# The first loads of a fused attention, pooling and LayerNorm layer in another order, and a scratch buffer shared

## The chip, the cores and the metric

The kernel runs on 8 cores of one Trainium2 chip. Each core has TensorE (PE, matrix products), VectorE (DVE, elementwise work), ScalarE (ACT, activation functions), GpSimd (POOL) and SyncE (SP), which run at their own pace and wait for one another by semaphores, and 16 DMA engines that serve the queues of all of them. The batch of 32 sequences is split: every core does four, with nothing exchanged. The metric is the time on the device, in microseconds (us), of the slowest core; less is better.

## The reference

One decoder layer with two token mixers side by side. For each sequence of 2048 tokens, 1024 features each:

```
h = x @ w_in                       # 1024 -> 2368 columns
x_q, x_kv, k_rope_raw, gate_a, u_pool, gate_b = split(h)     # 512,256,64,512,512,512
# mixer A: four heads of latent attention
q  = rms_norm(x_q)  * q_norm_g  @ w_uq      # per head 128 plain + 64 rotary columns
kv = rms_norm(x_kv) * kv_norm_g @ w_ukv     # per head 128 key + 128 value columns
o  = softmax(causal(q k^T * 192**-0.5)) v   # rotary part from cos/sin(positions)
y_a = o * silu(gate_a)
# mixer B: four channel groups, trailing windows of 2, 4, 8, 16 tokens
y_b = ((window_mean(u_pool) - u_pool) @ pool_w[g]) * pool_scale * silu(gate_b)
out = layer_norm(alpha * x + concat(y_a, y_b) @ w_out) * ln_g + ln_b
```

Inputs and output are float32; the kernel multiplies in bfloat16.

## The kernel before, in words

All weights stay in SBUF. The work goes in 16 token groups of 512 tokens, four for each of the four sequences. The program is one list, written out in order; each engine does its own instructions strictly in that order. A small tracker sets the waits: every buffer has a name, and an instruction that reads or writes a name waits for its last writer, one that writes also for its readers. This holds for loads too. A load that writes a name which an earlier load wrote waits, on the queue that issues it, until the earlier one has landed. `cols`, `poolc`, `lng_bc` and `lnb_bc` all carry the name "consts" (lines 215 to 219); `gq`, `gkv` and `pscale` all carry "constg" (lines 222 to 228). A reader of such a name waits for the last load that wrote it.

**Setup.** SP issues the small constants, then the first positions (`build_table`, line 271), then in `prep_weights` the norm gains and the weights `w_uq`, `w_ukv`, `pool_w` as float32 into space that the keys and values will use later (`Vaug`, `Kn`, `kdup` serve as staging). GpSimd issues on its own queue, with a cast to bfloat16, the first x tiles (`xbf`), `w_in` in six pieces in the order kr, u, ga, gb, xq, xkv, the next x tiles and `w_out`. In setup VectorE makes the rotary table's argument from the positions (L274 to L282), copies the transposed x out of PSUM (L340), makes the rotated columns of `w_in` (L295, L298), and turns the staged weights into bfloat16 with the norm gains multiplied in (L302 to L322). Only then come its instructions of the first group.

**A token group.** TensorE projects the transposed x with w_in (L360), 128 columns by 512 tokens to a chunk: four chunks for the pooling channels (evicted by ScalarE into `ubuf`), eight for the gates, four of x_q, two of x_kv, and last the rotary key chunk kr. VectorE makes the window sums by doubling steps between the two halves of `pws` (L380, L390). It multiplies the kr chunk by the table (L456), moves and adds the halves (L458, L459) and copies the result (L461). Then come the query projection (L486, evicted by L490 and L493), the key and value projections (L501, L510), pooling's small product (L517, L519), the residual x loads and the next group's table, attention (L559, L562, the exponential L568, L537), the transposes of the next x (L337), the output projection (L595), LayerNorm (L599 to L626, the last two with `lng_bc` and `lnb_bc`) and the stores.

In the projections the PSUM banks 0, 1, 5, 6 and 7 go round; a product waits for the eviction of what its bank held before. `scrX` is a float32 buffer of 128 x 512; `posi` is the same memory read as int32, so the positions load carries the name "scrX" and waits on SP for the previous group's L456 to L459.

```
dma(SP, d_c, lng_bc[:], ln_g[0:1, :].broadcast_to([128, 1024]), writes=[bf("consts")])
...
def prep_weights():
    load_slow_consts()          # gq, gkv, pscale, each waits for the one before
    dma(SP, d_st1, stg_uq, ..., writes=[bf("Vstage")])
```

Of the kernel before, what the change touches and what calls it, by code (L numbers as in the profile page):

```python
# [8 lines left out]
I32 = mybir.dt.int32  # L9
# [98 lines left out]
def build_nc(nseq=NSEQ):  # L108
# [22 lines left out]
    with ExitStack() as es:  # L131
        def sb(name, shape, dt):
            return es.enter_context(nc.sbuf_tensor(name, list(shape), dt))
# [53 lines left out]
        scrX = sb("scrX", [128, TG], F32)  # L187
        posi = scrX[:].bitcast(I32)
# [29 lines left out]
        dma(SP, d_c, lng_bc[:], ln_g[0:1, :].broadcast_to([128, 1024]), writes=[bf("consts")])  # L218
        dma(SP, d_c, lnb_bc[:], ln_b[0:1, :].broadcast_to([128, 1024]), writes=[bf("consts")])
# [51 lines left out]
        def build_table(si, tg):  # L271
            tok0 = tg * TG
            dma(SP, pos_sem, posi[:], positions[si:si + 1, tok0:tok0 + TG].broadcast_to([128, TG]), writes=[bf("scrX")])
            op(DVE, lambda: nc.vector.tensor_copy(out=tabu[:], in_=posi[:]), reads=[bf("scrX")], writes=[bf("tabu")])  # L274
# [3 lines left out]
            op(DVE, lambda: nc.vector.tensor_copy(out=posi[:], in_=tabu[:]), reads=[bf("tabu")], writes=[bf("scrX")])  # L278
            op(DVE, lambda: nc.vector.tensor_copy(out=tabT[:], in_=posi[:]), reads=[bf("scrX")], writes=[bf("tabT")])
# [10 lines left out]
        def prep_weights():  # L290
            load_slow_consts()
            dma(SP, d_st1, stg_uq, w_uq.rearrange("(kc p) c -> p kc c", p=128), writes=[bf("Vstage")])
            dma(SP, d_st2, stg_ukv, w_ukv.rearrange("(kc p) c -> p kc c", p=128), writes=[bf("Kstage")])
            dma(SP, d_st3, stg_pw, pool_w.rearrange("g c d -> c g d"), writes=[bf("kdstage")])
            op(DVE, lambda: nc.vector.tensor_scalar(out=w_in_bf[:, :, C_ROT:C_ROT + 32], in0=w_in_bf[:, :, C_KR + 32:C_KR + 64],  # L295
# [56 lines left out]
        for si in range(nseq):  # L352
            for tg in range(NTG):
# [90 lines left out]
                for c in range(2):  # L444
# [239 lines left out]
```

How the kernel before makes its waits and increments, by code:

```python
def _wait_deps(E, reads, writes):  # L57
    deps = []
    for b in reads:
        if b.w is not None:
            deps.append(b.w)
    for b in writes:
        if b.w is not None:
            deps.append(b.w)
        deps.extend(b.r.values())
    for t in deps:
        if t.eng is E and E.is_pe:
            continue
        if E.seen.get(t.key, 0) >= t.val:
            continue
        E.h.wait_ge(t.sem, t.val)
        E.seen[t.key] = t.val
# [12 lines left out]
def op(E, fn, reads=(), writes=(), inc=True):  # L85
    _wait_deps(E, reads, writes)
    ins = fn()
    if inc:
        E.n += 1
        ins.then_inc(E.sem, 1)
        tok = Tok(E.sem, E.name, E.n, E)
    else:
# [15 lines left out]
def build_nc(nseq=NSEQ):  # L108
# [514 lines left out]
                       reads=[bf(f"xres{xs}"), bf(f"mvb{xs}"), bf(f"mvc{xs}")], writes=[bf(f"xres{xs}")])  # L623
                    op(DVE, lambda xs=xs: nc.vector.tensor_tensor(out=xres[:, xs, :], in0=xres[:, xs, :], in1=lng_bc[:], op=ALU.mult),
                       reads=[bf(f"xres{xs}"), bf("consts")], writes=[bf(f"xres{xs}")])
                    op(DVE, lambda xs=xs: nc.vector.tensor_tensor(out=xres[:, xs, :], in0=xres[:, xs, :], in1=lnb_bc[:], op=ALU.add),
                       reads=[bf(f"xres{xs}"), bf("consts")], writes=[bf(f"xres{xs}")])
                    dma(SP, st_sem[xs], out[si, t0:t0 + 128, :], xres[:, xs, :], reads=[bf(f"xres{xs}")])
        while tail_pending:
            tail_pending.pop(0)()
        for xs in range(4):
            nc.sync.wait_ge(st_sem[xs].sem, st_sem[xs].n)
    return nc
```

## Time and profile before

| | us |
|---|---|
| median of 2 runs | 1593.44 (1589.94 and 1596.93) |
| the profiled execution | 1589.42 |
| its span on the slowest core, core 7 | 1588.4 |
| the shortest span of a core, core 3 | 1580.6 |
| busy on core 7: TensorE, VectorE, ScalarE, GpSimd | 1446.7, 1016.6, 735.9, 41.7 |

The span is counted from a core's first instruction to its last; the time of an execution is a little longer. Busy times are sums over an engine's instructions. A busy TensorE says nothing of its clock, which the profile gives apart as the granted clock: 1.00 is its upper level, 2.4 GHz, 0.50 its lower, 1.2 GHz, and a mean between them is a mixture. Of the 16 DMA engines a window's view shows how many packets each queue moved and what share of the 16 engines' time they took; q1 is SP's queue, q0 GpSimd's. Packets overlap a little on an engine, so the shares can add up to somewhat over 100%.

### The profile page before, as it was taken

The page shows a single profiled execution, that of the slowest core. Times are in us where ns is not written, and L with a number is a line of the kernel's source. Part 1 is how long each engine was busy: PE and PEld are TensorE (multiplying, and loading weights), DVE is VectorE, ACT ScalarE, POOL GpSimd, SP SyncE. Part 2 cuts the span into 40 slices and gives each one's busy share as a digit, 9 for nine tenths or more (in the row PEclk, how much of TensorE's full clock was granted, in tenths as well). Part 3 has the DMA queues.
Part 4 walks back from the last instruction along what each step waited for, and adds up shares of the span by engine and source line. Part 5 has one row for each costly group of instructions (what it writes and reads, how often), then busy time and mean ns, then how long its engine had stood idle before and what let it go on. Part 6 is the DMA issues. An engine that isn't in the chain of part 4 may idle for free.

```text
span 1588.4 us, 27584 instructions; the slowest of 8 cores (1580.6 to 1588.4 us)
## 1 busy us (share of the span) xinstructions
PE 1446.7 (91%) x8992; PEld 737.5 (46%) x8992; DVE 1016.6 (64%) x1850; ACT 735.9 (46%) x1393; POOL 41.7 (3%) x81
## 2 busy tenths in 40 slices
PE   1959998999999989998998999999899899999994
PEld 1424453645544454453644445464454445445462
DVE  1288677385478767567177876738537876856717
ACT  0413543646552544543834354374565254454382
POOL 2000000000000000000000000000000000000000
PEclk9969999999999999999999999999999999999997
DMA  9923122120131312022022212213012121300201
GB/s 141 206 52 101 39 54 87 28 107 8 28 113 28 113 28 106 8 41 100 2 67 73 72 69 41 100 23 112 8 28 107 34 106 29 112 8 14 93 2 53
DMA packets 40747, 100.88 MB, mean 64 GB/s; under 512 B 6176, under 2 KB 11936, under 8 KB 40608
## 3 DMA queue, kind: packets, MB, share of 16 engines
q1 hardware_dynamic: 23968, 75.29, 13.2%
q0 software_dynamic: 16640, 23.83, 10.1%
q8 instruction: 76, 1.25, 0.3%
q14 instruction: 63, 0.52, 0.1%
HBM read 89.37 MB, written 33.55 MB: 77 GB/s over the span
## 4 chain that ended last, share of the span: by engine, by line
PE 73%; DVE 13%; issue 6%; DMA 4%; ACT 3%; DVEq 0%; SPq 0%; ACTq 0%
PE pb L360 28%; PE pb L595 13%; PE pb L537 9%; PE pb L559 7%; PE pb L562 7%; PE pb L486 4%; DVE Vaug L510 2%; DVE Kn L501 2%; DMA kdup<-pool_w 2%; DVE yT L519 2%; DVE qr L493 2%; DVE xT L340 1%; DVE qn L490 1%; PE pb L337 1%; DMA gq<-q_norm_g 1%
## 5 line engine op out<-in xcount | busy, mean ns | idle before, releaser
L360 PE MATMUL pb<-xT,w_in_bf 128*128 128x512 bf16 x2432 | 542.4, 380 | 1.0 <-DVE w_in_bf L295 1.0
L568 ACT ACTIVATE pT<-pb,smalls 128x512 bf16<-128x512 f32 (+3 forms) x640 | 372.2, 625 | 275.7 <-PE pb L562 175.8
L360 PEld LDWEIGHTS pb<-xT,w_in_bf 128*128 128x128 bf16 x2432 | 236.9, 98 | 284.1 <-issue 4.7
L559 PE MATMUL pb<-qn,Kn 128*128 128x512 bf16 (+3 forms) x640 | 230.8, 361 | 19.8 <-DVE yT L519 18.6
L537 PE MATMUL pb<-Vaug,pT 128*128 128x129 bf16 x2176 | 233.7, 223 | 11.3 <-DVE rs L545 2.7
L562 PE MATMUL pb<-qr,kdup 128*128 128x512 bf16 (+3 forms) x640 | 230.6, 360 | 0.0
L595 PE MATMUL pb<-w_out_bf,yT 128*128 128x512 bf16 x1024 | 223.6, 379 | 1.4 <-DVE yT L585 1.2
L537 PEld LDWEIGHTS pb<-Vaug,pT 128*128 128x128 bf16 x2176 | 160.6, 99 | 134.0 <-issue 49.1
L545 DVE RECIPROCAL rs<-pb 128x2 f32<-128x2 f32 x128 | 21.7, 170 | 272.5 <-PE pb L537 269.7
L595 PEld LDWEIGHTS pb<-w_out_bf,yT 128*128 128x128 bf16 x1024 | 99.0, 98 | 120.4 <-issue 2.6
L610 ACT ACTIVATE mv<-mv,smalls 128x1 f32<-128x1 f32 x64 | 19.0, 297 | 287.5 <-DVE mv L606 287.5
L486 PE MATMUL pb<-xq_bf,w_uq_bf 128*128 128x512 bf16 x512 | 116.3, 385 | 15.4 <-DVE scrX L456 14.3
L599 DVE SCALAR_TENSOR_TENSOR xres<-xres,pb 128x512 f32<-128x512 f32 x128 | 88.0, 687 | 29.8 <-PE pb L595 23.5
L603 DVE BATCH_NORM_STATS2 stats<-xres 128x6 f32<-128x512 f32 x128 | 88.8, 694 | 13.9 <-DVE xres L599 0.9
L486 PEld LDWEIGHTS pb<-xq_bf,w_uq_bf 128*128 128x128 bf16 x512 | 49.3, 99 | 74.9 <-issue 20.1
L624 DVE TENSOR_TENSOR xres<-xres,lng_bc 128x1024 f32<-128x1024 f32 x64 | 78.4, 1225 | 7.1 <-DVE xres L621 0.5
L626 DVE TENSOR_TENSOR xres<-xres,lnb_bc 128x1024 f32<-128x1024 f32 x64 | 78.4, 1225 | 6.7
L559 PEld LDWEIGHTS pb<-qn,Kn 128*128 128x128 bf16 x640 | 64.0, 100 | 35.9 <-issue 30.1
L337 PE MATMUL pb<-mats_bf,xbf 128*128 128x128 bf16 x512 | 40.5, 223 | 38.5 <-DVE xT L340 27.9
L380 DVE TENSOR_TENSOR pws<-pws 128x512 f32<-128x512 f32 (+1 forms) x96 | 66.9, 696 | 10.0
L456 DVE TENSOR_TENSOR scrX<-pb,tabT 128x512 f32<-128x512 f32 x16 | 11.1, 691 | 95.5 <-PE pb L360 95.5
L405 ACT ACTIVATE sgb<-pb 128x512 bf16<-128x512 f32 x64 | 38.3, 598 | 72.2 <-PE pb L360 72.2
(85 smaller groups left out, 1374.7 us busy)
## 6 DMA issues: line engine op xcount, KB each, us to landing
xres<-x SPq DMA_DIRECT2D x64, 512.0 KB, 5.9
out<-xres SPq DMA_DIRECT2D x64, 512.0 KB, 3.0
xbf<-x POOLq DMA_DIRECT2D x64, 256.0 KB, 6.0
w_in_bf<-w_in POOLq DMA_DIRECT2D x4, 1024.0 KB, 33.4
scrX<-positions SPq DMA_DIRECT2D x16, 256.0 KB, 3.3
w_out_bf<-w_out POOLq DMA_DIRECT2D x1, 2048.0 KB, 54.5
Vaug<-w_uq SPq DMA_DIRECT2D x1, 1536.0 KB, 17.3
Kn<-w_ukv SPq DMA_DIRECT2D x1, 1024.0 KB, 23.5
```

What stands on the lines that cost most here:

```text
L360: op(PE, lambda kc=kc, bi=bi: nc.tensor.matmul(banks[bi][:], lhsT=w_in_bf[:, kc, c0:c0 + 128], rhs=xT[:, kc, :], start=(kc == 0), stop=(kc ...
L380: op(DVE, lambda dst=dst, src=src, lo2=lo2, sh=sh, L=L: nc.vector.tensor_tensor(out=dst[:, lo2:L], in0=src[:, lo2:L], in1=src[:, lo2 - sh: ...
L486: op(PE, lambda kc=kc, bi=bi, h=h, c0=c0: nc.tensor.matmul(banks[bi][:], lhsT=w_uq_bf[:, kc, h, c0:c0 + 128], rhs=xq_bf[:, kc, :], start=( ...
L537: op(PE, lambda ql=ql, pb=pb, gcol=gcol: nc.tensor.matmul(banks[pb][:, gcol:gcol + 129], lhsT=pT[:, slot, ql * 128:(ql + 1) * 128], rhs=Va ...
L559: op(PE, lambda bi=bi, kb=kb, c0=c0, h=h: nc.tensor.matmul(banks[bi][:, c0:TG], lhsT=Kn[:, h, kb * 128:(kb + 1) * 128], rhs=qn[:, h, c0:TG ...
L562: op(PE, lambda bi=bi, kb=kb, c0=c0, h=h, j=j: nc.tensor.matmul(banks[bi][:, c0:TG], lhsT=kdup[:, kb * 128:(kb + 1) * 128], rhs=qr[:, h, c ...
L568: op(ACT, lambda bi=bi, slot=slot, c0=c0: nc.scalar.activation(out=pT[:, slot, c0:TG], in_=banks[bi][:, c0:TG], func=AF.Exp, bias=zero_col ...
L595: op(PE, lambda c=c, bi=bi, half=half, tt=tt: nc.tensor.matmul(banks[bi][:], lhsT=yT[:, c, tt * 128:(tt + 1) * 128], rhs=w_out_bf[:, c, ha ...
L599: op(DVE, lambda bi=bi, half=half, xs=xs: nc.vector.scalar_tensor_tensor(out=xres[:, xs, half * 512:(half + 1) * 512], in0=xres[:, xs, hal ...
L603: op(DVE, lambda half=half, xs=xs: nc.vector.bn_stats(out=stats[:, xs, half * 6:(half + 1) * 6], in_=xres[:, xs, half * 512:(half + 1) * 5 ...
L624: op(DVE, lambda xs=xs: nc.vector.tensor_tensor(out=xres[:, xs, :], in0=xres[:, xs, :], in1=lng_bc[:], op=ALU.mult), reads=[bf(f"xres{xs}" ...
L626: op(DVE, lambda xs=xs: nc.vector.tensor_tensor(out=xres[:, xs, :], in0=xres[:, xs, :], in1=lnb_bc[:], op=ALU.add), reads=[bf(f"xres{xs}") ...
```

## The change

Four edits. `lng_bc` and `lnb_bc` get a name and a semaphore of their own ("lnc") and are issued after the norm gains instead of before the positions. In `prep_weights` the three large weight loads are issued before the three norm gains. `posi` becomes a buffer of its own. `scrX` is gone: L456 to L459 use the first half of `pws` in its place. No computation is changed.

```diff
--- before.py
+++ after.py
@@ -184,8 +184,7 @@
         ubuf = sb("ubuf", [128, 4, HALO + TG], F32)
         pws = sb("pws", [128, 2, HALO + TG], F32)
         pooled_on = sb("pooled_on", [128, 4, TG], BF16)
-        scrX = sb("scrX", [128, TG], F32)
-        posi = scrX[:].bitcast(I32)
+        posi = sb("posi", [128, TG], I32)
         pT = sb("pT", [128, 3, TG], BF16)
         rs = sb("rs", [128, 4, 2], F32)
         yT = sb("yT", [128, 8, TG], BF16)
@@ -215,8 +214,7 @@
         d_c = dsem("consts")
         dma(SP, d_c, cols[:], cst_cols, writes=[bf("consts")])
         dma(SP, d_c, poolc[:].rearrange("p g t -> p (g t)"), pool_c, writes=[bf("consts")])
-        dma(SP, d_c, lng_bc[:], ln_g[0:1, :].broadcast_to([128, 1024]), writes=[bf("consts")])
-        dma(SP, d_c, lnb_bc[:], ln_b[0:1, :].broadcast_to([128, 1024]), writes=[bf("consts")])
+        d_ln = dsem("lnc")
         d_g = dsem("constg")
 
         def load_slow_consts():
@@ -270,13 +268,13 @@
 
         def build_table(si, tg):
             tok0 = tg * TG
-            dma(SP, pos_sem, posi[:], positions[si:si + 1, tok0:tok0 + TG].broadcast_to([128, TG]), writes=[bf("scrX")])
-            op(DVE, lambda: nc.vector.tensor_copy(out=tabu[:], in_=posi[:]), reads=[bf("scrX")], writes=[bf("tabu")])
+            dma(SP, pos_sem, posi[:], positions[si:si + 1, tok0:tok0 + TG].broadcast_to([128, TG]), writes=[bf("posi")])
+            op(DVE, lambda: nc.vector.tensor_copy(out=tabu[:], in_=posi[:]), reads=[bf("posi")], writes=[bf("tabu")])
             op(DVE, lambda: nc.vector.tensor_scalar(out=tabu[:], in0=tabu[:], scalar1=cols[:, 0:1], scalar2=cols[:, 1:2],
                                                     op0=ALU.mult, op1=ALU.add),
                reads=[bf("tabu"), bf("consts")], writes=[bf("tabu")])
-            op(DVE, lambda: nc.vector.tensor_copy(out=posi[:], in_=tabu[:]), reads=[bf("tabu")], writes=[bf("scrX")])
-            op(DVE, lambda: nc.vector.tensor_copy(out=tabT[:], in_=posi[:]), reads=[bf("scrX")], writes=[bf("tabT")])
+            op(DVE, lambda: nc.vector.tensor_copy(out=posi[:], in_=tabu[:]), reads=[bf("tabu")], writes=[bf("posi")])
+            op(DVE, lambda: nc.vector.tensor_copy(out=tabT[:], in_=posi[:]), reads=[bf("posi")], writes=[bf("tabT")])
             op(DVE, lambda: nc.vector.tensor_tensor(out=tabu[:], in0=tabu[:], in1=tabT[:], op=ALU.subtract),
                reads=[bf("tabT"), bf("tabu")], writes=[bf("tabu")])
             op(DVE, lambda: nc.vector.scalar_tensor_tensor(out=tabu[:], in0=tabu[:], scalar=0.5, in1=tabu[:],
@@ -288,10 +286,12 @@
                reads=[bf("tabu")], writes=[bf("tabT")])
 
         def prep_weights():
-            load_slow_consts()
             dma(SP, d_st1, stg_uq, w_uq.rearrange("(kc p) c -> p kc c", p=128), writes=[bf("Vstage")])
             dma(SP, d_st2, stg_ukv, w_ukv.rearrange("(kc p) c -> p kc c", p=128), writes=[bf("Kstage")])
             dma(SP, d_st3, stg_pw, pool_w.rearrange("g c d -> c g d"), writes=[bf("kdstage")])
+            load_slow_consts()
+            dma(SP, d_ln, lng_bc[:], ln_g[0:1, :].broadcast_to([128, 1024]), writes=[bf("lnc")])
+            dma(SP, d_ln, lnb_bc[:], ln_b[0:1, :].broadcast_to([128, 1024]), writes=[bf("lnc")])
             op(DVE, lambda: nc.vector.tensor_scalar(out=w_in_bf[:, :, C_ROT:C_ROT + 32], in0=w_in_bf[:, :, C_KR + 32:C_KR + 64],
                                                     scalar1=-1.0, scalar2=None, op0=ALU.mult),
                reads=[bf("w_in_kr")], writes=[bf("w_in_rot")])
@@ -453,11 +453,11 @@
                     pending.append(lambda sl=sl, c=c: ssq_kv_mm(sl, c))
                 bi_kr = inproj_chunk(C_KR)
                 flush_pending()
-                op(DVE, lambda bi=bi_kr: nc.vector.tensor_tensor(out=scrX[:], in0=banks[bi][:], in1=tabT[:], op=ALU.mult),
-                   reads=[bbuf[bi_kr], bf("tabT")], writes=[bf("scrX")])
-                op(DVE, lambda: nc.vector.tensor_copy(out=tabu[0:64, :], in_=scrX[64:128, :]), reads=[bf("scrX")], writes=[bf("tabu")])
-                op(DVE, lambda: nc.vector.tensor_tensor(out=kdup[0:64, tok0:tok0 + TG], in0=scrX[0:64, :], in1=tabu[0:64, :], op=ALU.add),
-                   reads=[bf("scrX"), bf("tabu")], writes=[bf("kdup"), bf("kdstage")])
+                op(DVE, lambda bi=bi_kr: nc.vector.tensor_tensor(out=pws[:, 0, 0:TG], in0=banks[bi][:], in1=tabT[:], op=ALU.mult),
+                   reads=[bbuf[bi_kr], bf("tabT")], writes=[bf("pws0")])
+                op(DVE, lambda: nc.vector.tensor_copy(out=tabu[0:64, :], in_=pws[64:128, 0, 0:TG]), reads=[bf("pws0")], writes=[bf("tabu")])
+                op(DVE, lambda: nc.vector.tensor_tensor(out=kdup[0:64, tok0:tok0 + TG], in0=pws[0:64, 0, 0:TG], in1=tabu[0:64, :], op=ALU.add),
+                   reads=[bf("pws0"), bf("tabu")], writes=[bf("kdup"), bf("kdstage")])
                 op(DVE, lambda: nc.vector.tensor_copy(out=kdup[64:128, tok0:tok0 + TG], in_=kdup[0:64, tok0:tok0 + TG]),
                    reads=[bf("kdup")], writes=[bf("kdup")])
 
@@ -622,9 +622,9 @@
                                                                   scalar2=mv[:, xs, 3:4], op0=ALU.mult, op1=ALU.add),
                        reads=[bf(f"xres{xs}"), bf(f"mvb{xs}"), bf(f"mvc{xs}")], writes=[bf(f"xres{xs}")])
                     op(DVE, lambda xs=xs: nc.vector.tensor_tensor(out=xres[:, xs, :], in0=xres[:, xs, :], in1=lng_bc[:], op=ALU.mult),
-                       reads=[bf(f"xres{xs}"), bf("consts")], writes=[bf(f"xres{xs}")])
+                       reads=[bf(f"xres{xs}"), bf("lnc")], writes=[bf(f"xres{xs}")])
                     op(DVE, lambda xs=xs: nc.vector.tensor_tensor(out=xres[:, xs, :], in0=xres[:, xs, :], in1=lnb_bc[:], op=ALU.add),
-                       reads=[bf(f"xres{xs}"), bf("consts")], writes=[bf(f"xres{xs}")])
+                       reads=[bf(f"xres{xs}"), bf("lnc")], writes=[bf(f"xres{xs}")])
                     dma(SP, st_sem[xs], out[si, t0:t0 + 128, :], xres[:, xs, :], reads=[bf(f"xres{xs}")])
 
         while tail_pending:
```

On SP's queue this gives another order at the start. Before (the names `Vaug`, `Kn` and `kdup` are the staging space of w_uq, w_ukv and pool_w):

```order
L100 DMA cols<-cst_cols 128x8
L100 DMA poolc<-pool_c 128x64
L100 DMA lng_bc<-ln_g 128x1024
L100 DMA lnb_bc<-ln_b 128x1024
L100 DMA scrX<-positions 128x512
L100 DMA gq<-q_norm_g 128x4x1
L100 DMA gkv<-kv_norm_g 128x2x1
L100 DMA pscale<-pool_scale 128x4x1
L100 DMA Vaug<-w_uq 128x4x768
L100 DMA Kn<-w_ukv 128x2x1024
L100 DMA kdup<-pool_w 128x4x128
L100 DMA xres<-x 128x1024 x4
```

And with the change, the same stretch of SP's queue:

```order
L100 DMA cols<-cst_cols 128x8
L100 DMA poolc<-pool_c 128x64
L100 DMA posi<-positions 128x512
L100 DMA Vaug<-w_uq 128x4x768
L100 DMA Kn<-w_ukv 128x2x1024
L100 DMA kdup<-pool_w 128x4x128
L100 DMA gq<-q_norm_g 128x4x1
L100 DMA gkv<-kv_norm_g 128x2x1
L100 DMA pscale<-pool_scale 128x4x1
L100 DMA lng_bc<-ln_g 128x1024
L100 DMA lnb_bc<-ln_b 128x1024
L100 DMA xres<-x 128x1024 x4
```

Positions and the three weights have moved up, the norm gains and the LayerNorm rows down, and the residual x loads are still last.

On VectorE the order is the same; in each group, between the last pooling instruction and the evictions of the query projection, only the buffer differs:

```order
 L390 SCALAR_TENSOR_TENSOR pooled_on<-ubuf,pws 128x512
-L456 TENSOR_TENSOR scrX<-pb,tabT 128x512
-L458 COPY tabu<-scrX 64x512
-L459 TENSOR_TENSOR kdup<-scrX,tabu 64x512
+L456 TENSOR_TENSOR pws<-pb,tabT 128x512
+L458 COPY tabu<-pws 64x512
+L459 TENSOR_TENSOR kdup<-pws,tabu 64x512
 L461 COPY kdup<-kdup 64x512
```

Nothing moved here. The orders of TensorE, ScalarE and GpSimd are unchanged too.

## Rows read from the trace of the kernel before

**Rows 1.** The page: busy us (share of the span) and instructions of each engine.

```profile
PE 1446.7 (91%) x8992; PEld 737.5 (46%) x8992; DVE 1016.6 (64%) x1850; ACT 735.9 (46%) x1393; POOL 41.7 (3%) x81
```

**Rows 2.** Timeline, core 7, to 100 us: start, duration, instruction, [idle before <-releaser].

```profile
15.82 0.44 SPq L100 DMA_DIRECT2D scrX<-positions  x1
...
29.47 0.43 DVE L274 CAST tabu<-scrX 128x512 f32<-128x512 int32 x1 [29.47 <-DMA scrX<-positions]
...
36.18 26.15 PE L360 MATMUL pb<-xT,w_in_bf 128*128 128x512 bf16 x112 [0.98 <-DVE w_in_bf L295]
...
43.73 1.10 SPq L100 DMA_DIRECT2D Vaug<-w_uq  x1
...
61.20 0.62 DVE L302 TENSOR_SCALAR w_uq_bf<-Vaug,gq 128x768 bf16<-128x768 f32 x1 [24.80 <-DMA Vaug<-w_uq]
...
66.82 1.89 PE L360 MATMUL pb<-xT,w_in_bf 128*128 128x512 bf16 x8
...
68.45 0.49 DVE L314 TENSOR_SCALAR w_ukvk_bf<-Kn,gkv 128x512 bf16<-128x512 f32 x1 [1.16 <-DMA Kn<-w_ukv]
...
72.85 3.61 PE L486 MATMUL pb<-xq_bf,w_uq_bf 128*128 128x512 bf16 x16
...
76.48 1.23 DVE L322 TENSOR_SCALAR pool_w_bf<-kdup 128x128 bf16<-128x128 f32 x4 [5.76 <-DMA kdup<-pool_w]
...
89.89 0.68 DVE L456 TENSOR_TENSOR scrX<-pb,tabT 128x512 f32<-128x512 f32 x1
...
90.72 1.86 PE L486 MATMUL pb<-xq_bf,w_uq_bf 128*128 128x512 bf16 x4 [14.26 <-DVE scrX L456]
...
99.26 3.07 DVE L501 TENSOR_TENSOR Kn<-pb,rinvkv 128x512 bf16<-128x512 f32 x4
```

**Rows 3.** DMA issues, core 7, to 100 us: count, size, us from issue to landing.

```profile
gq<-q_norm_g SPq DMA_DIRECT2D x1, 2.0 KB, 16.9
gkv<-kv_norm_g SPq DMA_DIRECT2D x1, 1.0 KB, 10.0
pscale<-pool_scale SPq DMA_DIRECT2D x1, 2.0 KB, 9.7
```

**Rows 4.** Timeline of VectorE on core 6, 60 to 100 us.

```profile
80.89 0.68 DVE L456 TENSOR_TENSOR scrX<-pb,tabT 128x512 f32<-128x512 f32 x1
```

**Rows 5.** Spans and mean granted clock of two of the eight cores.

```profile
core 6: 1581.1 us, clock 0.979
core 7: 1588.4 us, clock 0.975
```

**Rows 6.** DMA issues, core 7, window 5.5 to 6.5 us: the second piece, "u".

```profile
w_in_bf<-w_in POOLq DMA_DIRECT2D x1, 1024.0 KB, 23.5
```

**Rows 7.** DMA issues, core 7, window 9.2 to 10.3 us: the last piece, "xkv".

```profile
w_in_bf<-w_in POOLq DMA_DIRECT2D x1, 512.0 KB, 55.6
```

**Rows 8.** DMA queues, 49 to 65 us: packets, MB, share of the 16 engines.

```profile
q1 hardware_dynamic: 1177, 2.63, 58.0%
q0 software_dynamic: 1187, 1.19, 51.7%
```

**Rows 9.** DMA queues, 65 to 76.4 us: SP's queue.

```profile
q1 hardware_dynamic: 633, 1.01, 32.4%
```

**Rows 10.** DMA queues, 3 to 16 us: GpSimd's queue.

```profile
q0 software_dynamic: 1869, 1.39, 91.6%
```

**Rows 11.** DMA queues, 76.4 to 90 us: SP's queue.

```profile
q1 hardware_dynamic: 376, 1.34, 28.9%
```

**Rows 12.** Window: busy us of PE, PEld, DVE, ACT, POOL, clock, DMA share, GB/s.

```profile
76.50:90.70 14.20, 0.00 (x0) 0.01 (x1) 12.11 (x28) 0.00 (x0) 0.00 (x0) 0.65 0.75 173
```

**Rows 13.** Timeline, core 7, 171 to 182 us: the second group, same instructions.

```profile
171.72 0.69 DVE L456 TENSOR_TENSOR scrX<-pb,tabT 128x512 f32<-128x512 f32 x1 [6.75 <-PE pb L360]
...
179.54 3.07 DVE L501 TENSOR_TENSOR Kn<-pb,rinvkv 128x512 bf16<-128x512 f32 x4
```

**Rows 14.** Waits of SP over the span: total us, times, longest.

```profile
SPq L71 <- DVE scrX L456: 243.3, 15, 31.1
```

## The prediction

> **What bounds the kernel now.** I read the busy table first, then the order of time at the start, the spans of the cores, and last the DMA queues by window. TensorE is busy 91% of the span [rows 1], so only a stage in which it idles is worth much. The change touches the loads that SP issues at the start, and two buffer names in each of the 16 token groups. So the question is what the start costs.
>
> The order of time [rows 2] shows it on core 7, the slowest. TensorE begins L486 at 72.85, stops for want of a bank, and resumes at 90.72 after a wait of 14.26 us for VectorE's L456, which ran at 89.89. VectorE was late because it had waited for loads: 24.80 us for w_uq before L302, 1.16 us for w_ukv before L314, 5.76 us for pool_w before L322. SP issued w_uq only at 43.73. Why so late: gq, gkv and pool_scale all write the one tracked name "constg", so each is issued only when the one before has landed, 16.9, 10.0 and 9.7 us after its issue [rows 3], and w_uq stands behind all three in SP's order. Positions, issued at 15.82, stand likewise behind lng_bc and lnb_bc; L274 waited 29.47 us for them [rows 2].
>
> Does that start reach the end? Core 6 reaches L456 at 80.89 [rows 4] and ends at 1581.1; core 7 reaches it at 89.89 and ends at 1588.4 [rows 5]. From there on they need 1500.2 and 1498.5 us: of 9.0 us of lateness 7.3 come out at the end. So **the end is the start of the first L456 plus about 1499 to 1500 us**, and the change is worth what it moves that instruction.
>
> **The change, part by part.**
>
> *Positions earlier.* They are issued at about 3.2 us instead of 15.82: nothing but poolc's issue is ahead of them, and that waits for cols. L274 and the rest of the table, and the eight copies of xT behind it, then run well before any weight lands, and TensorE could start the input projection sooner. But it needs w_in's pieces. The piece "u", issued near 5.7, lands after 23.5 us, at 29.2 [rows 6]; the last, "xkv", issued near 9.2, lands after 55.6 us, at 64.8 [rows 7], and is first used at 66.82 [rows 2]. That is 2.0 us of slack, so the earlier start alone gains at most 2.0 us at the projection's end, and I book it at nothing.
>
> *w_uq, w_ukv, pool_w before the small constants.* VectorE's L302 needs w_uq and all three small constants, since it waits for the last write of "constg". Two arrivals decide when L456 comes, one on VectorE's side and one on TensorE's.
>
> (a) *VectorE: the constants' chain.* q1, SP's queue, and q0, GpSimd's, share 16 engines. In 49 to 65 us, with both full, q1 moved 1177 packets and q0 1187, though q1's held 2.63 MB and q0's 1.19 [rows 8]: one packet each in turn. (The Trainium skill, "DMA: Bandwidth & Descriptors", section "Queues, rings and completion order", has each engine go round its queues packet by packet. By that rule the sum is the one below; with a sharing by bytes it would be that of the slower rival.) Ahead of gq now stand positions with 128 packets, w_uq 512, w_ukv 256 and pool_w 512: 1408. Their own time is at most q1's share of the two windows in which the last three went, 58.0% of 16 us [rows 8] and 32.4% of 11.4 us [rows 9], together 13 us, and some 1 us for positions. In turn with them go 1408 packets of q0, small ones at that time: in 3 to 16 us q0's 1869 took 91.6% of 13 us [rows 10], so 9 us for 1408. From 3.2 us on, with 2 us to start: 28 us. gq adds 4 (it landed at 16.3 + 16.9 = 33.2, positions ahead of it at 29.4) [rows 2, 3], gkv 10.0 and pool_scale 9.7: 52 us. L302 follows. From L302 to L456 the trace has 28.7 us (61.20 to 89.89), less 1.16 and 5.76 us of waits for loads that will long have landed: 21.8 us. VectorE is at L456 by **74**.
>
> (b) *TensorE: w_in is pushed back.* What q1 moves sooner, q0 moves later. Up to xkv's landing w_in shared with all of q1 but the rest of w_ukv, pool_w and the residual rows. Those took 3.7 us of engine time up to 76.4 [rows 9] and 3.9 us more up to 90 [rows 11]. So xkv comes 3.7 to 7.6 us later. I take 4.5, near the low end: lng_bc, lnb_bc and the residual rows behind them are issued only when pool_scale has landed, and by then the last piece is in its last quarter. xkv lands at 69.3; from its first use to L486 TensorE takes 6.0 us (66.82 to 72.85) [rows 2]. It is ready at **75.3**. The piece "u", too, comes later, by up to 8 us or so; TensorE has 7.0 us of slack there (36.2, when the wait for the xT copies ended, against 29.2) and waits for xkv afterwards anyway.
>
> L456 comes with the later of the two, at 75.5: **14.3 us** sooner on core 7. As w_in's landing is nearly the same on all cores, the slowest afterwards is one with the longer remainder: +1.7 us (1500.2 against 1498.5), and +1.0 for scatter.
>
> *The clock.* In 76.5 to 90.7 us TensorE did nothing, and the granted clock was 0.65 on average [rows 12], so that part of the stretch lay at its lower level, 1.2 GHz. From L456 to L501 the first group takes 9.4 us (89.89 to 99.26) [rows 2], a later one 7.8 (171.72 to 179.54) [rows 13]. Without the idle stretch 1.5 us go as well; if TensorE's new short waits for w_in lower the clock instead, nothing does. (The Trainium skill, "TensorE: Matmul & The Clock Gate", Part 1, has the array at half rate after idleness until activity releases it: by that rule −1.5, without it 0.)
>
> *lng_bc and lnb_bc.* They go behind pool_scale and land near 61 and 71. They are first read at L624, at the group's end, well behind L501 at 99.26 [rows 2]: nothing, with at least 28 us of cover.
>
> *pws for scrX, and posi by itself.* Sizes, engine and order are unchanged. L456 waits for TensorE's last chunk in a steady group (6.75 us) [rows 13], and pws0's readers are VectorE instructions ahead of it. SP need no longer wait for L456 and L459 before it issues the next positions, a wait of 243.3 us in 15 [rows 14], but nobody waited for that load. I take zero; its bounds are a few tenths of a microsecond per group either way, ±5 in all.
>
> **Sum.** −14.3 + 1.7 + 1.0 − 1.5 = −13.1 us. The profiled execution had a span of 1588.4 us and took 1589.4, so 1576.3. The median of the two runs shown, 1593.4, lies 4 us above it and the faster of them 0.5; I add 2. **1578 us.**
>
> **Rivals.**
> - *The constants' chain becomes the wait, and the kernel is slower.* pool_scale is now last of a queue of over 3 MB, and VectorE does nothing without it. At the rate that q1 had early, lnb_bc and positions, 768 KB from about 15.5 (lnb_bc goes just ahead of positions) to 29.4 us, 55 KB per us [rows 2], the 3072 KB ahead of gq take 56 us: 59, gq 63, pool_scale 83; L456 at 104.5, and the time is 1578 + 29 = 1607. It decides from a landing of pool_scale after 68 us on (89.89 − 21.8). For it: the chain is serial and comes last. Against: the equal packet counts [rows 8]. Chance 0.08.
> - *Half of it.* At the rate of w_uq to pool_w, 2816 KB from 43.73 to 76.4 [rows 2], 86 KB per us, L456 comes at 84, 6 us sooner than before: 1586. The same if xkv comes 7.6 us later and the clock falls in the waits. Chance 0.20.
> - *w_in is not held up.* Then L456 comes at 73 and the scatter goes: 1574 or a little less. Chance 0.13.
> - *The gain doesn't last.* What the start gives is given back behind L456, because residual rows or w_out, which the traffic holds where they were, are asked for 14 us sooner: 1590 to 1592. Against it stands core 6, which is 9.0 us early at L456 and keeps 7.3. Chance 0.07.
> - The forecast, 1574 to 1582: 0.52.
>
> **Range and chances.** 1569 to 1595 takes in all but the slower rival and the outer ends of the others. A measurement of this kernel tells a change from none at about 2%, 32 us, and no case above reaches that. Faster by over 2%: 0.02; within 2%: 0.96; slower by over 2%: 0.02.
>
> **What would show it.** In the profile of the changed kernel: w_uq issued near 4 us and pool_w landed before 35; pool_scale landed near 52 and L302 right behind; xkv's chunks at 69 to 71, with short waits of TensorE for w_in pieces ahead of them; L456 at 74 to 79; no long wait at L486; the clock at its upper level there; all cores closer together. Wrong would be L302 beyond 60 us, w_in's last piece beyond 75, or more than 1502 us from L456 to the end.

## The result, and the profile after

The changed kernel takes 1583.8 us in the median of its runs, the kernel before 1590.8 over its runs beside it. The ratio is **0.9961, 95% interval 0.9944 to 0.9979**: 6.2 us faster, with 3 to 9 us in the interval, clear of noise but far below the 2% that was called the limit of the measurement. The forecast was 13 us, so the direction is right and the size twice too large. The profiled execution took 1586.2 us; it is one of the longer ones, by 2 us. In some executions the cores of one die have a lower granted clock and take longer, whatever the kernel; the ratios leave out the plain cases, but milder ones remain in the runs of e9 to e11 and of the kernel before beside them, so for these a mean span of the cores is given as well, over the executions in which no core's clock lay below 0.97.

The page and the spans say first that the work is the same and the start is not over yet. This is the page of the changed kernel, then its shortest and longest core:

```profile
PE 1448.1 (91%) x8992; PEld 737.6 (47%) x8992; DVE 1016.9 (64%) x1850; ACT 735.6 (46%) x1393; POOL 41.9 (3%) x81
...
L360 PE MATMUL pb<-xT,w_in_bf 128*128 128x512 bf16 x2432 | 548.0, 382 | 25.6 <-DMA w_in_bf<-w_in 25.6
```

```profile
core 6: 1574.1 us, clock 0.983
core 7: 1585.1 us, clock 0.977
```

Against [rows 1] the work is the same to within 1.4 us on each engine, and core 7 is 3.3 us shorter, core 6 7.0 us [rows 5]. New is that TensorE waits for pieces of w_in, 25.6 us in all. Of these, 14.6 us come before its first product at 35.93, where the kernel before did not start until 36.18 either [rows 2]; 11.0 us come later and are what counts. The timeline of core 7 at the start shows where (start, duration, instruction, idle before it and its releaser):

```profile
3.64 0.42 SPq L100 DMA_DIRECT2D Vaug<-w_uq  x1
...
35.93 9.20 PE L360 MATMUL pb<-xT,w_in_bf 128*128 128x512 bf16 x32 [14.58 <-DMA w_in_bf<-w_in]
...
40.99 0.37 SPq L100 DMA_DIRECT2D pscale<-pool_scale  x1
41.41 0.90 SPq L100 DMA_DIRECT2D lng_bc<-ln_g  x1
...
46.19 7.07 PE L360 MATMUL pb<-xT,w_in_bf 128*128 128x512 bf16 x32 [1.06 <-DMA w_in_bf<-w_in]
...
54.29 0.62 DVE L302 TENSOR_SCALAR w_uq_bf<-Vaug,gq 128x768 bf16<-128x768 f32 x1 [26.04 <-DMA pscale<-pool_scale]
...
58.56 0.34 SPq L100 DMA_DIRECT2D lnb_bc<-ln_b  x1
...
58.95 2.33 SPq L100 DMA_DIRECT2D xres<-x  x4
...
59.72 9.26 PE L360 MATMUL pb<-xT,w_in_bf 128*128 128x512 bf16 x32 [6.46 <-DMA w_in_bf<-w_in]
...
72.45 6.26 PE L360 MATMUL pb<-xT,w_in_bf 128*128 128x512 bf16 x16 [3.48 <-DMA w_in_bf<-w_in]
...
75.27 0.69 DVE L390 SCALAR_TENSOR_TENSOR pooled_on<-ubuf,pws 128x512 bf16<-128x512 f32 x1
...
88.70 0.69 DVE L456 TENSOR_TENSOR pws<-pb,tabT 128x512 f32<-128x512 f32 x1 [12.74 <-PE pb L360]
```

These answer to [rows 2]. VectorE is where it was expected: L302 at 54.29, its last pooling instruction at 75.27. Then it waits 12.74 us for TensorE. TensorE is late because w_in is late: 6.46 us of wait at piece gb, 3.48 at xq. From xq's arrival at 72.45 to L456 it works for 16.3 us without a wait for a load. So on this core xq is the last piece that holds it up; xkv landed at 79.7 and was first needed at 82.65. On the seven other cores TensorE's last wait for w_in is at xkv. On core 4:

```profile
74.87 1.89 PE L360 MATMUL pb<-xT,w_in_bf 128*128 128x512 bf16 x8 [2.80 <-DMA w_in_bf<-w_in]
...
80.92 0.69 DVE L456 TENSOR_TENSOR pws<-pb,tabT 128x512 f32<-128x512 f32 x1 [7.02 <-PE pb L360]
```

The waits cost more than their length. Behind them TensorE ran for a while at its lower clock: the 32 products at 59.72 took 9.26 us and the 16 at 72.45 took 6.26, where 32 took 7.07 at 46.19. The windows of these two stretches have a granted clock of 0.76 and 0.58 (the columns are those of [rows 12]):

```profile
59.70:69.00 9.30, 9.26 (x32) 3.55 (x32) 7.82 (x21) 1.79 (x3) 0.59 (x1) 0.76 1.04 178
72.40:78.80 6.40, 6.35 (x18) 2.33 (x19) 3.05 (x6) 1.08 (x2) 0.00 (x0) 0.58 1.07 233
```

The DMA issues in the windows of [rows 6, 7] read now:

```profile
w_in_bf<-w_in POOLq DMA_DIRECT2D x1, 1024.0 KB, 30.1
```

```profile
w_in_bf<-w_in POOLq DMA_DIRECT2D x1, 1024.0 KB, 63.9
w_in_bf<-w_in POOLq DMA_DIRECT2D x1, 512.0 KB, 70.5
```

The piece u took 30.1 us from its issue instead of 23.5, xq 63.9 instead of 44.4, and xkv 70.5 instead of 55.6: 14.9 us later. The 14.3 us that TensorE waited at L486 are gone, but 11.0 us of new waits ahead of L360 and about 4.8 us at the lower clock have taken their place.

### The profile page after: what moved, and what is told of

It reads as the page before. It is cut to its first block, busy times and chain, and to the rows that moved or that the text cites. A ratio compares the mean times of both kernels' runs of the same rounds, so it can differ in the third digit from the quotient of the medians.

```text
span 1585.1 us, 27556 instructions; the slowest of 8 cores (1574.1 to 1585.1 us)
## 1 busy us (share of the span) xinstructions
PE 1448.1 (91%) x8992; PEld 737.6 (47%) x8992; DVE 1016.9 (64%) x1850; ACT 735.6 (46%) x1393; POOL 41.9 (3%) x81
## 4 chain that ended last, share of the span: by engine, by line
PE 69%; DVE 17%; issue 7%; ACT 3%; DMA 2%; another core or an unknown queue 1%; DVEq 0%; POOL 0%; ACTq 0%; POOLq 0%
PE pb L360 26%; PE pb L595 11%; PE pb L537 9%; PE pb L559 7%; PE pb L562 7%; PE pb L486 4%; DMA w_in_bf<-w_in 2%; DVE Vaug L510 2%; DVE Kn L501 2%; DVE qr L493 2%; DVE yT L519 2%; DVE qn L490 1%; DVE xT L340 1%; PE pb L337 1%; DVE stats L603 1%
## 5 line engine op out<-in xcount | busy, mean ns | idle before, releaser
L360 PE MATMUL pb<-xT,w_in_bf 128*128 128x512 bf16 x2432 | 548.0, 382 | 25.6 <-DMA w_in_bf<-w_in 25.6
L360 PEld LDWEIGHTS pb<-xT,w_in_bf 128*128 128x128 bf16 x2432 | 237.8, 98 | 313.5 <-issue 37.6
L486 PE MATMUL pb<-xq_bf,w_uq_bf 128*128 128x512 bf16 x512 | 113.1, 379 | 0.0
L599 DVE SCALAR_TENSOR_TENSOR xres<-xres,pb 128x512 f32<-128x512 f32 x128 | 88.0, 687 | 29.4 <-PE pb L595 23.5
L603 DVE BATCH_NORM_STATS2 stats<-xres 128x6 f32<-128x512 f32 x128 | 88.8, 694 | 13.2
L456 DVE TENSOR_TENSOR pws<-pb,tabT 128x512 f32<-128x512 f32 x16 | 11.1, 691 | 110.2 <-PE pb L360 110.2
L486 PEld LDWEIGHTS pb<-xq_bf,w_uq_bf 128*128 128x128 bf16 x512 | 48.8, 97 | 56.7
L401 ACT ACTIVATE sga<-pb 128x512 bf16<-128x512 f32 x64 | 38.2, 597 | 73.5 <-PE pb L360 73.5
```

The source lines that it names most:

```text
L360: op(PE, lambda kc=kc, bi=bi: nc.tensor.matmul(banks[bi][:], lhsT=w_in_bf[:, kc, c0:c0 + 128], rhs=xT[:, kc, :], start=(kc == 0), stop=(kc ...
L486: op(PE, lambda kc=kc, bi=bi, h=h, c0=c0: nc.tensor.matmul(banks[bi][:], lhsT=w_uq_bf[:, kc, h, c0:c0 + 128], rhs=xq_bf[:, kc, :], start=( ...
L599: op(DVE, lambda bi=bi, half=half, xs=xs: nc.vector.scalar_tensor_tensor(out=xres[:, xs, half * 512:(half + 1) * 512], in0=xres[:, xs, hal ...
L603: op(DVE, lambda half=half, xs=xs: nc.vector.bn_stats(out=stats[:, xs, half * 6:(half + 1) * 6], in_=xres[:, xs, half * 512:(half + 1) * 5 ...
```

## The experiments

Eleven kernels, compared with the kernel before, each in 6 to 13 runs. The table has for each the ratio, on the eight cores of the profiled execution the time from the issue of xkv (near 9.2 us) to its landing, and the starts of L302 and L456 (by their instructions; in e5 and e11 the lines bear numbers two lower). The kernels were timed in three batches on different chips, each beside the kernel before, so ratios compare better than microseconds.

| | ratio (95%) | xkv lands after | L302 | L456 |
|---|---|---|---|---|
| before | 1 | 53.4 to 55.6 | 56 to 61 | 81 to 90 |
| the change | 0.9961 (0.9944 to 0.9979) | 63.9 to 70.5 | 51 to 55 | 79 to 89 |
| e1 buffers only | 0.9988 (0.9967 to 1.0008) | 52.7 to 55.9 | 56 to 58 | 79 to 84 |
| e2 gains first | 0.9924 (0.9897 to 0.9950) | 52.9 to 56.0 | 43 to 46 | 73 to 77 |
| e3 LN rows early | 1.0055 (1.0035 to 1.0075) | 51.2 to 55.4 | 69 to 74 | 90 to 96 |
| e4 rest held | 0.9920 (0.9892 to 0.9949) | 49.8 to 52.3 | 49 to 54 | 71 to 75 |
| e5 LN rows held | 0.9967 (0.9947 to 0.9987) | 59.5 to 65.5 | 50 to 56 | 82 to 86 |
| e6 residual rows held | 0.9935 (0.9913 to 0.9957) | 54.3 to 62.1 | 49 to 55 | 74 to 81 |
| e7 gains together | 1.0030 (1.0010 to 1.0051) | 62.2 to 71.0 | 30 to 33 | 83 to 94 |
| e8 weights behind ga | 0.9897 (0.9868 to 0.9927) | 49.8 to 52.4 | 46 to 48 | 72 to 75 |
| e9 weights behind gb | 0.9882 (0.9838 to 0.9927) | 48.9 to 51.1 | 52 to 54 | 65 to 68 |
| e10 weights behind xq | 1.0019 (0.9973 to 1.0065) | 39.7 to 42.2 | 63 to 66 | 79 to 82 |
| e11 positions ahead | 0.9966 (0.9918 to 1.0014) | 51.3 to 57.9 | 49 to 54 | 71 to 80 |

**e1: the buffers alone.** The loads stay in the order of before.

```diff
-        scrX = sb("scrX", [128, TG], F32)
-        posi = scrX[:].bitcast(I32)
+        posi = sb("posi", [128, TG], I32)
```

(and `pws[:, 0, 0:TG]` for `scrX` in L456 to L459.)

> Only the two buffer edits: posi by itself, pws in place of scrX; all loads in the order of before. Both theories: nothing. Ratio to before 0.998 to 1.002, first L456 at 85 to 90 us on the slowest core, remainder after it unchanged at 1498 to 1500 us. If the ratio were near 0.996, the gain of the change would not come from the start at all.

Measured 0.9988, interval across 1. L456 lay at 79.5 to 84.4 us in its profile, in the mean 81.3, below the 85 expected for the slowest core. The loads are in the order of before, where the profile had 85.6 in the mean. So L456 moves by some 4 us from one execution to another, and smaller differences in it between two profiles prove little. Taking pws for scrX is worth nothing that these runs can see. The gain of the change must then lie in the order of its loads; e2, e3 and e4, which share the two buffer edits and differ only in their loads, run from 0.9920 to 1.0055.

**e2: the LayerNorm rows deferred, the norm gains first as before.**

```diff
 def prep_weights():
+    load_slow_consts()
     dma(SP, d_st1, stg_uq, ...)          # then w_ukv, pool_w
-    load_slow_consts()
     dma(SP, d_ln, lng_bc[:], ...)
```

> Only the LayerNorm rows are deferred; the norm gains stay ahead of the three weights, as before. Theory A (what q1 moves ahead of w_in pushes w_in back, by its volume): little of q1 is ahead of w_in's first pieces, so u lands near 27, xkv near 66 us; pool_w lands near 66, L322 there, L456 near 79 on the slowest core; ratio 0.993 to 0.995, better than the whole change (0.9961). Theory B (w_in's last piece is late in the changed kernel for another reason, some DMA engines falling behind once the LayerNorm rows and residual rows run late): xkv lands beyond 72 here too, L456 at 82 or later, ratio 0.996 or above.

0.9924: this half of the change is twice as good as the whole. In the timeline of core 2, its slowest:

```profile
3.67 0.43 SPq L100 DMA_DIRECT2D gq<-q_norm_g  x1
...
25.41 0.37 SPq L100 DMA_DIRECT2D pscale<-pool_scale  x1
25.66 16.64 PE L360 MATMUL pb<-xT,w_in_bf 128*128 128x512 bf16 x63 [8.12 <-DMA w_in_bf<-w_in]
25.82 0.55 SPq L100 DMA_DIRECT2D Vaug<-w_uq  x1
...
45.73 0.62 DVE L302 TENSOR_SCALAR w_uq_bf<-Vaug,gq 128x768 bf16<-128x768 f32 x1 [27.09 <-DMA Vaug<-w_uq]
...
76.57 0.69 DVE L456 TENSOR_TENSOR pws<-pb,tabT 128x512 f32<-128x512 f32 x1 [7.69 <-PE pb L360]
```

TensorE starts at 25.66 instead of 35.93, since piece u shares with nothing large. xkv lands as in the kernel before, at 62 to 65 us; theory B, which had it beyond 72 us, is wrong. Theory A had L456 at 79 us on the slowest core; it came at 77.1.

**e3: the other half, weights ahead of gains with the LayerNorm rows left early.**

```diff
 dma(SP, d_c, poolc[:]..., writes=[bf("consts")])
+dma(SP, d_c, lng_bc[:], ..., writes=[bf("consts")])
+dma(SP, d_c, lnb_bc[:], ..., writes=[bf("consts")])
```

(against the changed kernel; the two lines behind `load_slow_consts()` go.)

> Only the order of weights and norm gains is changed; the LayerNorm rows stay ahead of the positions. Theory A: q1 is full from the start until the gains land, 12 us later than in the changed kernel: pool_scale near 65, L302 there, L456 at 86 to 88; u lands at 38 or later, xkv near 75; the loads that are late there (residual rows) come after w_in. Ratio 0.998 to 1.002. Theory B: with no LayerNorm rows late, xkv lands near 70 and VectorE's chain alone decides: L456 at 86 to 88 as well, but with TensorE waiting for VectorE at L486 by 8 us or more; under A that wait is 4 us or less.

1.0055, slower, and more so than expected (at most 1.002, with L456 at 86 to 88; it came at 90 to 96). This is the first rival of the prediction made real: the gains' chain ends a queue of 4 MB, VectorE gets it near 74 us, beyond the 68 us from which it decides. Core 4, the slowest:

```profile
18.16 0.88 SPq L100 DMA_DIRECT2D gq<-q_norm_g  x1
...
51.62 0.37 SPq L100 DMA_DIRECT2D gkv<-kv_norm_g  x1
60.69 0.37 SPq L100 DMA_DIRECT2D pscale<-pool_scale  x1
...
73.95 0.62 DVE L302 TENSOR_SCALAR w_uq_bf<-Vaug,gq 128x768 bf16<-128x768 f32 x1 [38.51 <-DMA pscale<-pool_scale]
...
96.37 1.87 PE L486 MATMUL pb<-xq_bf,w_uq_bf 128*128 128x512 bf16 x4 [10.28 <-DVE pws L456]
```

It also corrected theory A, which had xkv near 75 us and TensorE's wait at 4 us or less: xkv took 51.2 to 55.4 us from issue, no longer than before, and the wait was 10.28. With the weights early, w_in's pieces ga, gb and xq land 8 to 9 us later than in the kernel before, in the mean of the cores, and the last, xkv, does not.

**e4: LayerNorm rows and residual rows held until w_in has landed.**

```diff
-dma(SP, d_ln, lng_bc[:], ..., writes=[bf("lnc")])
+dma(SP, d_ln, lng_bc[:], ..., reads=[bf("w_in_xkv")], writes=[bf("lnc")])
```

(the same `reads` for `lnb_bc` and `xres`.)

> The changed kernel, but the LayerNorm rows and the residual rows wait on SP until w_in's last piece has landed. Theory A (volume): their packets, some 9 us of the 16 engines' time between 48 and 80 us, no longer run ahead of w_in: xkv lands at 68 to 71 instead of 73 to 80, L456 at 75 to 77, end of the slowest core near 1574, ratio 0.991 to 0.993. Theory C (w_in is late because of the three weights ahead of it; u, ga and gb are already 7, 9 and up to 15 us late before a residual row moves): xkv no earlier than 75, L456 at 81 or later, ratio 0.995 to 0.997.

0.9920. xkv now lands after 49.8 to 52.3 us on every core, **13 to 19 us sooner than in the changed kernel**, with the weights ahead exactly as there. Theory C is wrong. Theory A has the direction but not the size: it counted 9 us of engine time for these loads and had xkv at 68 to 71 us, and it landed at 59 to 61. L456 comes at 71 to 75, with VectorE waiting for TensorE at most 1.2 us; this is what the prediction had for the change itself. The DMA queues in 49 to 65 us, of the changed kernel on core 7 and of this one on core 1:

```profile
q0 software_dynamic: 1865, 1.67, 81.4%
q1 hardware_dynamic: 397, 0.82, 26.5%
```

```profile
q0 software_dynamic: 2419, 2.54, 115.8%
...
q1 hardware_dynamic: 5, 0.00, 0.0%
```

In the same 16 us q0, with w_in in it, moves 2.54 MB instead of 1.67.

**e5 and e6: one of the two held, the other not.**

```diff
# e5: the LayerNorm rows, held, behind xres and the next positions
-            dma(SP, d_ln, lng_bc[:], ...)          # in prep_weights
+                if si == 0 and tg == 0:            # after build_table(nsi, ntg)
+                    dma(SP, d_ln, lng_bc[:], ..., reads=[bf("w_in_xkv")], ...)
# e6: the residual rows
-dma(SP, xr_sem[tt], xres[:, tt, :], ..., writes=[bf(f"xres{tt}")])
+dma(SP, xr_sem[tt], xres[:, tt, :], ..., reads=[bf("w_in_xkv")], writes=[...])
```

> The changed kernel with only the LayerNorm rows held back: they wait for w_in's last piece and stand behind the residual rows and the next positions. The residual rows then follow pool_scale at once, near 41 us, instead of 59. Theory A (volume ahead of w_in): 2 MB of residual rows take the place of 1 MB of LayerNorm rows, so w_in's last piece is as late as in the changed kernel or later, 73 to 80 us, L456 at 80 to 88, ratio 0.995 to 1.000. Theory D (the LayerNorm rows are costly by themselves: their 4 KB packets took 320 to 366 ns in the changed kernel against 190 in the kernel before): xkv lands below 70, L456 below 77, ratio 0.991 to 0.993.

> The changed kernel with only the residual rows (and the next positions behind them) held back until w_in's last piece has landed; the LayerNorm rows run as in the change. Theory A: 1 MB less ahead of w_in's tail than with everything running, 1 MB more than with everything held: xkv lands at 64 to 68, L456 at 73 to 76 with VectorE's chain deciding, ratio 0.991 to 0.994. Theory D (the LayerNorm rows are what is costly): xkv beyond 72, L456 beyond 79, ratio 0.995 or above.

With only the residual rows in front xkv takes 59.5 to 65.5 us, ratio 0.9967; with only the LayerNorm rows 54.3 to 62.1, ratio 0.9935; with neither 49.8 to 52.3; with both 63.9 to 70.5. In the mean of the cores these are 61.6, 57.4, 51.4 and 66.6. So the 2 MB of residual rows cost 10.2 us, the 1 MB of LayerNorm rows 6.0, and both together 15.2: about 5 to 6 us per MB, nearly adding up. Neither by itself explains the change, and theory D, which had e5 below 0.993, is wrong: the volume explains most. (The two are not quite alike otherwise: in e5 the residual rows are issued near 41 us, in the change at 55 to 60.) Two of A's details were missed. xkv landed at 69 to 75 us in e5 and not at 73 to 80, and in e6 at 63 to 71 with L456 at 74 to 81, where 64 to 68 and 73 to 76 had been expected.

**e7: the gains without their chain.** A name and a semaphore for each.

```diff
-d_g = dsem("constg")
+d_g, d_gk, d_gp = dsem("constg"), dsem("constk"), dsem("constp")
```

> The changed kernel with a name and a semaphore for each norm gain, so that SP no longer waits between them. L302 can then start near 34 to 38 us instead of 51 to 55. If the constants' chain were what binds the change, L456 would come 15 us sooner, near 70, ratio 0.988. Theory A: the chain is a brake that keeps the LayerNorm rows and the residual rows behind; without it lng is issued near 12 and the residual rows near 50 us; u, ga and gb land as in the changed kernel or later, xkv at 73 to 80, and L456 stays at 79 to 88 with VectorE idle for 20 us before it, ratio 0.995 to 1.000.

1.0030, slower than before. The timeline of core 7:

```profile
22.01 3.54 SPq L100 DMA_DIRECT2D lng_bc<-ln_g  x1
...
32.16 0.62 DVE L302 TENSOR_SCALAR w_uq_bf<-Vaug,gq 128x768 bf16<-128x768 f32 x1 [2.66 <-DMA gq<-q_norm_g]
...
48.23 2.48 SPq L100 DMA_DIRECT2D xres<-x  x4
...
70.73 12.93 PE L360 MATMUL pb<-xT,w_in_bf 128*128 128x512 bf16 x48 [10.07 <-DMA w_in_bf<-w_in]
...
94.20 0.69 DVE L456 TENSOR_TENSOR pws<-pb,tabT 128x512 f32<-128x512 f32 x1 [36.55 <-PE pb L360]
```

VectorE starts L302 22 us sooner and then waits 36.55 us for TensorE. The serial waits on SP that look like the fault are in this order a brake that keeps 3 MB off w_in; taken away, it costs 11 us against the change. The column for xkv does not show this, since xkv lands as in the change. The pieces ahead of it do: in the mean of the cores gb lands at 64.9 us instead of 54.7 and xq at 72.6 instead of 64.4. The wait of 10.07 us above is the one for gb. The issue of lng was expected near 12 us and came at 22.01, because SP itself was held up at its issues (gkv alone took 9.92 us).

**e8 to e10: versions drawn from this.** The gains together and first; the three weights held until a piece of w_in has landed; residual rows and LayerNorm rows until the last; VectorE's preparation of the weights behind the first group's pooling.

```diff
-dma(SP, d_st1, stg_uq, ..., writes=[bf("Vstage")])
+dma(SP, d_st1, stg_uq, ..., reads=[bf("w_in_ga")], writes=[bf("Vstage")])   # e9: gb, e10: xq
...
-        tail_pending = []
+        tail_pending = [prep_late]        # L302 to L322, run after the pooling
```

> A version drawn from the runs so far: the three gains issued together and ahead; the three weights wait for w_in's piece ga, residual rows and LayerNorm rows for its last piece, the LayerNorm rows last of all; VectorE's preparation of the weights (L302 to L322) stands behind the first group's pooling instead of ahead of it. Theory A: w_in's u lands near 25, xkv near 55 to 58, pool_w near 60 to 64, L456 at 63 to 68, no wait for positions beyond 2 us; ratio 0.984 to 0.988, near 1565 us. If the 16 engines' total work binds otherwise (weights late): L456 at 70 to 74, ratio 0.989 to 0.992.

> As the version before it, but the three weights wait for w_in's piece gb instead of ga. Theory A (one packet each in turn, so a piece is late by the large packets that are queued beside it): gb no longer shares with them and lands near 39, xq near 50 (it was 58), xkv near 57, pool_w near 60; TensorE has the projection done near 64, VectorE has the weights ready near 61 to 63; L456 at 63 to 67, 6 to 9 us sooner; ratio 0.985 to 0.987. Rival: the weights arrive too late, VectorE's ten microseconds of preparation stand ahead of L456 and the gain is given back: L456 at 69 to 73, ratio 0.989 to 0.991.

> The same once more, with the weights waiting for piece xq. w_in is alone until near 46 and ends near 52; the weights land near 56 (w_uq), 62, 66 us. TensorE is done with the projection near 61 and now waits for VectorE: L302 near 56, L322 near 66, L456 at 67 to 69. Theory A: a little slower than the version with gb, by 1 to 4 us, with TensorE waiting for L456 or w_uq where the other has a wait for w_in. Rival: the order of pieces no longer matters since the engines' total decides: same time within 1 us.

e8 missed theory A's range and came near its other case, for another reason: 0.9897, L456 at 72 to 75. The weights were there in time, but loading beside xq they made TensorE wait 6.43 us for that piece (core 0). e9 moved them behind gb and had L456 at 65 to 68 and spans of 1559.3 to 1566.2 us; its ratio is **0.9882 (0.9838 to 0.9927)**, short of the 0.985 to 0.987 expected but the best of all, and better than both kernels. Against e8 the intervals overlap. The spans of e8's cores, 1567.3 to 1571.0, lie above all of e9's in the two profiles, and the mean span is 1564.3 us over eight executions of e9 against 1568.5 over six of e8, with 1580.7 and 1580.9 for the kernel before beside them. e10 overshot: with the weights held until xq, xkv lands after 40 to 42 us, but the weights came too late, L302 at 63 to 66 instead of 56, L456 at 79 to 82 instead of 67 to 69. Its mean span is 1578.4 us (three executions), 14 us above e9's, where 1 to 4 had been expected; against the kernel before the ratio leaves it open. Core 3 of e9:

```profile
40.50 0.37 SPq L100 DMA_DIRECT2D Vaug<-w_uq  x1
...
48.35 3.61 PE L360 MATMUL pb<-xT,w_in_bf 128*128 128x512 bf16 x16 [0.61 <-DMA w_in_bf<-w_in]
...
66.51 1.23 DVE L322 TENSOR_SCALAR pool_w_bf<-kdup 128x128 bf16<-128x128 f32 x4 [4.39 <-DMA kdup<-pool_w]
67.69 0.69 DVE L456 TENSOR_TENSOR pws<-pb,tabT 128x512 f32<-128x512 f32 x1
```

Both engines arrive at L456 together there, and on the other cores VectorE waits for TensorE at most 3.4 us. That fits the two neighbours: with the weights earlier TensorE is late (e8, where VectorE waits 14 to 16 us), with the weights later VectorE is (e10, no wait). What the gains issued together and VectorE's later preparation are worth by themselves was not measured.

**e11: e4 with the next positions ahead.**

```diff
+                if nsi < nseq:
+                    build_table(nsi, ntg)          # now ahead of the xres loads
```

> The changed kernel with residual rows and LayerNorm rows held until w_in has landed, as in the earlier run, but the next positions ahead of them and the LayerNorm rows last of all. If the 4.3 us that L272 waited for positions there on cores 1 and 7 reached the end, as their longer remainder after L456 (1502.0 and 1500.9 against 1495.7 on core 0) says, the slowest core ends 2 to 4 us sooner: L456 at 71 to 76 as before, remainder at most 1498, ratio 0.989 to 0.991 against 0.992. Rival: that wait was hidden, ratio 0.992 to 0.993.

In e4 the next group's positions stood behind everything held, and L272 waited for them, here on core 1:

```profile
93.57 0.43 DVE L272 CAST tabu<-posi 128x512 f32<-128x512 int32 x1 [4.34 <-DMA posi<-positions]
```

In e11 that wait is gone on all eight cores, and from L456 to the end no core needs more than 1498.6 us, where e4 needed up to 1502.0. That part came as expected. But the total is not better: w_in's last piece landed after 51.3 to 57.9 us, later and with more scatter than in e4, and L456 at 71 to 80. The mean span is 1572.2 us (six executions) against e4's 1571.7; the ratio by itself is too wide to tell (0.9966, 0.9918 to 1.0014). Whether the positions, now issued at 44 us ahead of w_in's last pieces, cause that scatter or the chip did is open.

## Why the prediction was wrong

Point by point, by its own steps:

- *What bounds the start, and that the end follows L456*: right in the mean, not core by core. From L456 to the end the eight cores need 1496.7 us in the mean; forecast were 1497 to 1499 with the clock's part taken off. But core 6 reached L456 at 80.92, no sooner than before, and still ended 7.0 us earlier. Of this 2.3 us lie between L456 and L501, and 4.7 behind L501, for which nothing here accounts.
- *(a) VectorE's chain*: right. L302 at 54.29 against 52, last pooling instruction at 75.27 against 74. pscale ends the chain, 13.2 us from issue where 9.7 were taken.
- *(b) TensorE: w_in pushed back by 3.7 to 7.6 us, 4.5 taken*: **this is the step that failed.** xkv was 14.9 us later on core 7 (70.5 against 55.6), 9 to 15 on all, 12.2 in the mean. That w_in is pushed back was right and named; the term was mis-sized. The trace records 16 landings for each load, as many as there are DMA engines, and these show how. In the mean of the cores the average part of xkv landed at 64.2 us instead of 59.2, 5.0 later and near the 4.5 taken. The last part landed at 75.8 instead of 63.5, and TensorE waits for the last. The price was an average over 16 engines, and the parts drifted apart.
- *Why they drifted*: the loads beside w_in's tail are the cause. With the 3 MB of LayerNorm and residual rows held (e4) the average part lands at 57.0 and the last at 60.6, so the 3 MB cost the average 7.2 us and the last 15.2. The text expected them later, "only when pool_scale has landed", near 52. No rule makes them: they have a name of their own, so SP issues lng at 41.41, right behind the *issue* of pscale, and the residual rows at 58.95, while pieces of w_in were still on their way. This alone is not the error, since even the upper bound, 7.6 us, which counts all of the residual rows' time up to 90 us, is too low. A reading that fits is that queues take turns on each engine by itself, so that an engine that is behind with w_in lets more of the other loads' packets by than one that is ahead. It is not shown: the trace does not tell which engine moved a packet.
- *TensorE takes 6.0 us from xkv to the end of the projection*: right on five cores (6.05 us from xkv's first product to L456). On cores 2 and 6 it was 7.7, with a granted clock of 0.66 and 0.59 in the 3 us behind the wait. On core 7, the slowest, xq decides and not xkv. It was 19.5 us later than before, and the sum had no term for it.
- *w_in's landing is the same on all cores, +1 us of scatter*: wrong with (b). xkv took 63.9 to 70.5 us where before it took 53.4 to 55.6, L456 ranges from 79.4 to 88.7, and the cores' spans lie 11.0 us apart instead of 7.8.
- *The clock, −1.5*: right behind L456, and missed ahead of it. From L456 to L501 it is 7.8 us on every core (88.73 − 80.92 on core 6), 1.7 us less than before in the mean, and the granted clock in the stretch of [rows 12] is back near its upper level:

```profile
76.50:90.70 14.20, 14.20 (x71) 6.39 (x70) 1.79 (x3) 8.90 (x18) 0.00 (x0) 0.95 0.98 182
```

  But the new waits for w_in brought the lower clock to the products behind them, 4.8 us on core 7 and 1.7 us on cores 2 and 6. The forecast named this ("if TensorE's new short waits for w_in lower the clock instead") only as a gain that would be lost, and added nothing for it to (b).
- *Buffers, LayerNorm rows' own use, positions early*: zero each, as booked; e1 shows it for the buffers.
- *The sum*: on core 7 L456 moved by 1.2 us (89.89 to 88.70) and the remainder by 2.1 (1498.5 to 1496.4), together the 3.3 us of its span. In the mean of the cores it is 2.9 and 2.3 us, together 5.2. With 14.9 instead of 4.5 in (b) the forecast's sum would have been −2.7. That it comes near core 7's −3.3 is in part luck, since there xq and the clock decide. How the 5.2 us split is uncertain too: e1 put L456 4 us sooner than the profile of before, with the same order of loads. The shift of w_in is not uncertain, since before and e1 have xkv landing after 52.7 to 55.9 us on every core.

The level was off as well: 1578 us was reckoned from two runs of the kernel before with a median of 1593.4, where 23 runs gave 1590.8.

Of the rivals, "half of it" covers the outcome, by its second reason: xkv late (12.2 us and not 7.6) and the clock falling in the waits. The slower rival was right about its threshold, and e3 crossed it. One of the signs of being wrong came true: w_in's last piece beyond 75, at 79.7 us on core 7.

## What to carry to other kernels

When loads share engines with the one load that the critical engine eats piece by piece, ask of every other load not when it is needed only, but what it displaces when it is issued: here, pieces in the order of first use and everything not needed soon held by a wait on the last piece was better (e4, e9). Price such a load by when its last part lands, not by an average over the engines. A serial wait in a load queue may be the brake that protects such a stream; find out what it releases before removing it (e7). And check in the tracker which name makes a load wait: "later in the list" is not "after the landing".

## What was unexpected of the hardware

The same transfer's 16 parts drift apart under load. xkv's eighth and last parts landed 7 us apart before (57 and 65 us on core 7) and 18 us apart after the change (62 and 80), with the same loads in another order; with the 3 MB held they were 4 us apart (57 and 61). In the mean of the cores the average part and the last are 4.3 us apart before, 11.6 after the change and 3.6 in e4. And lng_bc, 512 KB, took 17.1 us from issue to landing when it ran beside w_in's tail at 41 us, against 8.8 us when it was issued at 6.6 us in the kernel before.
